# Moving the convolution's normalisation to later merge pieces in a two-layer decoder step

**Profiler page.** One profiled execution on the slowest core, in us unless ns is written; L12 is line 12 of the kernel. 1 busy time (PEld: TensorE's weight loads), 2 busy tenths in 40 slices (PEclk: granted clock), 3 DMA queues, 4 the chain that ended last, 5 costly groups with the idle time before them and its releaser, 6 DMA issues.

```text
span 2236.9 us, 31355 instructions
## 1 busy us (share of the span) xinstructions
PE 1631.0 (73%) x10944; PEld 1069.0 (48%) x10944; DVE 1567.8 (70%) x4170; ACT 656.0 (29%) x1647; POOL 721.5 (32%) x660
## 2 busy tenths in 40 slices
PE   9999987788797477878788647766999853334334
PEld 9866675566675055554433415543887610000002
DVE  4464269988766667877775577787876686776775
ACT  3121232421414242432132323342223332322222
POOL 0000056332232433342222234531323254454443
PEclk9999998899898588999899757876999865555556
DMA  9699899999899999999999999999999999999997
GB/s 338 250 385 402 335 406 420 384 418 400 327 410 419 422 420 421 422 412 422 421 390 421 421 421 414 409 393 396 420 417 421 409 400 421 422 421 421 422 421 317
DMA packets 127773, 895.56 MB, mean 400 GB/s; under 512 B 16096, under 2 KB 16928, under 8 KB 20480
## 3 DMA queue, kind: packets, MB, share of 16 engines
q0 software_dynamic: 83232, 604.02, 65.6%
q1 hardware_dynamic: 44384, 289.54, 32.1%
HBM read 885.39 MB, written 8.11 MB: 399 GB/s over the span
## 4 chain that ended last, share of the span: by engine, by line
PE 33%; DMA 28%; DVE 24%; issue 4%; ACT 4%; DVEq 3%; POOL 3%; SPq 0%; POOLq 0%; ACTq 0%
DMA uv<-uv_in,idx_u 22%; PE bank L1797 14%; DVE uv L1672 11%; PE bank L2109 5%; PE bank L2453 4%; DMA ring<-w_in 4%; DVE yB L1143 3%; PE bank L1803 3%; POOL uv L611 2%; DMA ring<-cache_in 2%; POOL merged L638 1%; ACT L675 1%; DVEq L1138 1%; ACT diag L1036 1%; DVE x L1695 1%
## 5 line engine op out<-in xcount | busy, mean ns | idle before, releaser
L611 POOL DMA_INDIRECT uv<-uv_in,idx_u x574 | 652.1, 1136 | 1294.5 <-PE bank L2453 634.1
L1672 DVE CUSTOM_DVE_ANT_0 uv<-uv,xrep 128x1024 f32<-128x1024 f32 x576 | 687.4, 1231 | 217.0 <-DMA uv<-uv_in,idx_u 209.6
L2453 PE MATMUL bank<-uv,diag 128*32 128x512 f32 x2176 | 393.0, 803 | 476.2 <-ACT diag L1036 470.3
L1797 PEld LDWEIGHTS bank<-xnT,ring 128*128 128x128 f32 x3168 | 434.5, 202 | 77.4 <-issue 68.3
L1797 PE MATMUL bank<-xnT,ring 128*128 128x160 f32 (+1 forms) x3168 | 456.2, 304 | 1.1 <-DMA ring<-w_in 1.0
L675 ACT ACTIVATE pick<-pick 128x2 f32<-128x2 f32 (+1 forms) x315 | 66.9, 213 | 1053.3 <-DVE pick L1672 1052.5
L2453 PEld LDWEIGHTS bank<-uv,diag 128*32 128x32 f32 x2176 | 49.4, 122 | 663.3 <-ACT diag L1036 598.0
L1143 DVE SCALAR_TENSOR_TENSOR yB<-ext_p,small,yB 128x128 f32<-128x128 f32 x960 | 275.2, 348 | 19.5
L675 ACT ACT_TABLE_LOAD x137 | 175.8, 1283 | 2.4
L1036 ACT ACTIVATE diag<-gated_fold,pick 128x32 f32<-128x32 f32 x574 | 153.1, 314 | 9.8 <-ACT pick L675 0.5
L2109 PE MATMUL bank<-ring,xnT 128*128 128x512 f32 x192 | 88.3, 615 | 0.0
(11 more groups left out here) (323 smaller groups left out, 1848.0 us busy)
## 6 DMA issues: line engine op xcount, KB each, us to landing
ring<-w_in SPq DMA_DIRECT2D x211, 1024.0 KB
uv<-cache_in SPq DMA_DIRECT2D x16, 1024.0 KB, 9.6
ring<-cache_in SPq DMA_DIRECT2D x16, 1024.0 KB
uv<-uv_in,idx_u POOLq DMA_INDIRECT x578, 13.9
uv<-w_in SPq DMA_DIRECT2D x4, 1024.0 KB, 10.3
ring<-w_in SPq DMA_DIRECT2D x6, 512.0 KB, 4.7
ext_s<-state_in SPq DMA_DIRECT2D x2, 1088.0 KB, 14.0
convs_out<-ext_s SPq DMA_DIRECT2D x2, 1088.0 KB, 24.7
```

Of the source, the lines that this page charges most:

```text
L611: nc.gpsimd.indirect_dma_start(out=uvbuf[2 * b + i], out_offset=None, in_=uv_in, in_offset=bass.IndirectOffsetOnAxis(ap=ids[:, c:c + 1], a ...
L1672: ins = V.tensor_tensor_reduce(out=u, in0=u, in1=xrep[gg % 2][:, :], scale=1.0, scalar=0.0, op0=ALU.mult, op1=ALU.add, accum_out=hid[:, c: ...
L1797: ins = MM(out, w[:, k, P * b:P * (b + 1)], rhs(k), start=k == 0, stop=k == KB - 1)
L2453: ins = MM(vbank[gg % 2][c:c + 32, :], diag[:, t % 4, i], uvbuf[2 * b + i][:, D + 512 * n:D + 512 * (n + 1)], start=first, stop=last)
```

**Starting point.**

- median of 3 runs: 2237.77 us (2236.97 to 2237.89)
- profiled execution, its own time: 2238.65 us
- its span in the trace: 2236.9 us
- busy share PE / DVE / ACT / POOL: 73% / 70% / 29% / 32%
- moved by DMA: 895.56 MB, mean 400 GB/s
- chain that ended last, by engine: PE 33%, DMA 28%, DVE 24%

**Reference program.**

```python
def _mixing_sublayer(x, mem_k, mem_v, conv_past, w):
    ...
    y_a, vn = _spatial_gate(gelu(u_a), gelu(v_a), w['a_ws'], w['a_bs'], w['a_ln_g'], w['a_ln_b'])
    glu = val_b * jax.nn.sigmoid(gate_b)
    ext = jnp.concatenate([conv_past, glu], axis=1)
    c = _causal_depthwise(ext, w['b_conv_w'], w['b_conv_b'])             # 31 taps
    y_b = jax.nn.silu(_layernorm(c, w['b_ln_g'], w['b_ln_b']))           # over 1024 channels
    y_m = _mem_attend(q_m, mem_k, mem_v)
    merged = (sigmoid(gl_a) * (y_a @ w['w_o_a']) + sigmoid(gl_b) * (y_b @ w['w_o_b'])
              + sigmoid(gl_m) * (y_m @ w['w_o_m']))
    return x + merged @ w['w_out'], vn, new_conv

def _peer(xn, wq, keys, u_tab, v_tab):
    ...
    hid = gelu(einsum('bd,bhkd->bhk', xb, u_tab[eid]))
    return einsum('bhk,bhkd->bd', g * hid, v_tab[eid])
```

**Modification.** In the odd portions the channel sum `csum` comes after piece 13 and no longer after piece 11. The sum of squares `csq` comes after piece 14 and no longer after piece 13, and Silu on ScalarE after the Tanh of piece 15 and no longer after that of piece 14. Pieces 16 to 23 read the outcome as before. The 62 steps of taps are dealt out anew: in portion 1 two steps ahead of the statistics of `va` and three in pieces 0 to 2 go away, and pieces 8 to 13 take 4, 4, 4, 3, 3, 3 (before: 4 in each of 8 to 11); in portion 3 pieces 8 to 13 take 2 each (before: 3 in each of 8 to 11).

```diff
@@ parts(m), the places of an odd portion
-        out += some("mg", 3 * h / 2, 9) + some("mg", h, 10, 11) + [("csum", 2.5)] + some("mg", h, 12, 13) + [("csq", 2.5)] + some("mg", h, *range(14, 24))
+        out += some("mg", 3 * h / 2, 9) + some("mg", h, 10, 11, 12, 13) + [("csum", 2.5)] + some("mg", h, 14) + [("csq", 2.5)] + some("mg", h, *range(15, 24))
@@ ScalarE
-                    yield from gates(8, 12)
+                    yield from gates(8, 14)
                     yield from squares()
-                    yield from gates(12, 14)
+                    yield from gates(14, 15)
                     yield from root()
-                    yield from gates(14, 15)
+                    yield from gates(15, 16)
                     swish()
-                    yield from gates(15, 24)
+                    yield from gates(16, 24)
@@ VectorE
                     yield place["va3"]
-                    if m == 1:
-                        conv(2)
@@ VectorE
                     taps = 1 if m in CACHED else 2
-                    yield from gated(0, 3, taps)
+                    yield from gated(0, 3, 1)
                     yield from norm_v_gain()
                     yield from gated(3, 5, taps)
                     yield from norm_v_bias()
                     yield from gated(5, 8, taps)
                     yield from spatial()
-                    yield from gated(8, 12, 3 if m in CACHED else 4)
+                    yield from gated(8, 11, 2 if m in CACHED else 4)
+                    yield from gated(11, 14, 2 if m in CACHED else 3)
                     conv(2 * CONV_W)
                     yield from centre()
-                    yield from gated(12, 14, 0)
+                    yield from gated(14, 15, 0)
                     yield from norm_c()
-                    yield from gated(14, 24, 0)
+                    yield from gated(15, 24, 0)
@@ TensorE
-                    yield from gated(10, 12, yMA)
+                    yield from gated(10, 14, yMA)
                     yield from sum_c()
-                    yield from gated(12, 14, yMA)
+                    yield from gated(14, 15, yMA)
                     yield from sum_squares()
-                    yield from gated(14, 16, yMA)
+                    yield from gated(15, 16, yMA)
```

**After the run.** About level: a run takes 0.20% more time than it did.

The changed kernel is slower: 2240.74 us median of 14 runs (2239.24 to 2245.98) beside 2237.2 us of the kernel before (2232.71 to 2240.71), ratio 1.0020 with a 95% interval of 1.0012 to 1.0027, some 2.7 to 6 us. The forecast was 2234 us, faster.

The account below looks back on a forecast made before the run. VectorE was taken to pace portion 1's stage around the channel sum. Of 8.90 us overlapped, 2 to 3 us stay against some 6 us of later taps, plus one or two: 4 us less, 2234 us, between 2227 and 2240.

Parts of the forecast that it names:

- VectorE paces the stage around the sum: Portion 1, 540 to 570 us: VectorE busy for 26.82 of 30 us, TensorE for only 16.23, DMA share down to 0.84.
- the moved taps: Five tap steps of about 1.2 us moved into pieces 11 to 13: VectorE ends its taps some 6 us later.
- TensorE's two pieces would fill its 7.5 us of waiting at the channel sum: Portion 1: TensorE does pieces 12 and 13, 8.90 us of products, while VectorE finishes the taps.
- 8.90 us of products counted as gain: Products of pieces 12 and 13, now ahead of portion 1's sum; about 2 to 3 us of them stay.
- one or two for the work taken away early: Five tap steps taken away before, two just ahead of the statistics, may return one or two us more.
- 4.8 us of lost transfer time: DMA share of 0.84 from 540 to 570 us in portion 1; this lost time bounds the gain.
- portion 3 would neither gain nor lose: The same stage in portion 3 holds DMA at 1.01, 421 GB/s, so removing a wait there should bring nothing.
- Silu would not bind: Silu ends at 598.55 us, its first reader starts at 607.88 us; one piece less, half of 8.90 us, fits.
- The prediction's way to the slower side: Moved taps hold back gathers, Silu then stalls pieces 16 and 17: some 5 us more, 2243 us; slower overall 0.15.

**Why the prediction was wrong.**

**The main cause.** The kernel became slower because the change moved five of portion 1's 62 tap steps out of earlier work, two ahead of the statistics and three in merge pieces 0 to 2, into pieces 11 to 13, where VectorE sets the pace. With portion 1 alone changed the kernel took 1.0018 of the kernel before (1.0009 to 1.0027); with the same late sums but these five steps left early it took 0.9991 (0.9982 to 1.0000). The difference, 0.0027 of 2236 us, is 6.0 us (3 to 9 us by the two intervals together), and five steps at the chain's pace of about 1.2 us are 6 us too (an estimate from the starts of their operations). Three more comparisons of late with early steps point the same way: 1.0020 and 1.0007 with both portions changed (3 us), 1.0041 and 1.0011 with Silu also one piece earlier (7 us), and 1.0039 (1.0025 to 1.0052) with the sums left where they were (9 us).

The traces show where. With the five steps late, the dot products of pairs 0 to 20 of portion 0 took 143.3 to 144.2 us in four traces, with them early 145.3 to 147.6 us in five: the lighter earlier work does save 3 us. From pair 20 to pair 44 it is lost again with more: with late sums 196.4 to 199.8 us for 191.6 to 195.5 us, with the sums left where they were 204.2 us for 194.1 and 195.9 us. From 540 to 640 us DMA ran at 330 to 351 GB/s with the steps late and at 355 to 367 with them early.

**That VectorE paces the stage around the sum: right.** It is busy for 26.82 of 30 us from 540 to 570 us before and 27.89 after. The prediction counted the moved taps at 6 us, and that term is about what they cost.

**That TensorE's two pieces would fill its 7.5 us of waiting at the channel sum: right as a wait, small as time.** The wait fell from 7.5 us to 3.1 us with the change and to 1.9 us with the taps left early. But TensorE then waits at the next thing that VectorE has to deliver: its waits for the diagonal blocks, which ScalarE can scale only behind VectorE's dot products, grew from 13.9 to 20.5 us from 540 to 625 us, and to 18.1 us with portion 1 alone changed and its taps left early. Both waits together were 21.4 us before, 23.6 us after and 20.0 us in that kernel. One of them in the changed kernel, right ahead of the sum, with ScalarE's own wait for VectorE (start, us, line, what, idle time before it):

```profile
573.89 0.20 ACT L675 ACTIVATE pick<-pick 128x2 f32<-128x2 f32 x1 [5.54 <-DVE pick L1671]
...
574.71 1.94 PE L2452 MATMUL bank<-uv,diag 128*32 128x512 f32 x8 [4.00 <-ACT diag L1036]
```

So even with the taps left early only about 2 us of the whole came of it (0.9991 of 2236 us, with an interval that touches 1). What is gained up to the sum is missing behind it. With late sums and early taps pairs 32 to 36 took 35.0 to 35.1 us in three traces (37.2 and 37.9 us with portion 1 as before), but pairs 36 to 44, from the sum to the reading of Silu, 59.9 to 60.4 us (57.2 us in all three kernels with early sums in portion 1): together 94.9 to 95.5 us for 94.3 and 95.1 us. A likely reason, not tested by itself: before, pieces 12 and 13 ran while VectorE centred and ScalarE squared; now one piece lies between the two sums.

**The step that failed: 8.90 us of products counted as gain.** The prediction set 6 us of moved taps against 8.90 us of products that run ahead of the sum, kept 2 to 3 us, added one or two for the work taken away early, and forecast 4 us less. The gain was never the 8.90 us that move, but what the filled wait is worth, about 2 us (0 to 4 by its interval), since most of the wait came back at the diagonal blocks; the 6 us stood against that. The one or two us for the lighter earlier work were not kept either: the 3 us that pairs 0 to 20 saved were gone by pair 44. The prediction also bounded its gain by 4.8 us of lost transfer time, from a DMA share of 0.84 over 30 us; by bytes, 323 of 421 GB/s, the loss there was 7.0 us, but such a bound does not say how much of it a change wins.

**That portion 3 would neither gain nor lose, since its DMA is full at the sum: wrong by some 2 us.** Portion 3 alone changed took 1.0009 (1.0000 to 1.0018), at the edge of what the timing resolves; the traces bear it out. The DMA engines stay at 420 GB/s around the sum, but the end of that mixing, 1760 to 1820 us, fell from 391 to 377 GB/s (373 with portion 3 alone changed, 393 with portion 1 alone changed and its taps early). From the gather of pair 174 to the last one the three traces with portion 3's sums late, and Silu as in the change, take 651.4 to 652.0 us, the four with its sums early 648.3 to 649.4 us. Why this starves DMA some 100 us behind the sum was not isolated, nor whether the later sum or the tap steps, spread over six pieces for four in the same runs, do it.

**That Silu would not bind: right for its own readers, but it holds up another one.** In portion 1 of the changed kernel Silu ended at 605.49 us and its first reader started at 612.53 us. But on ScalarE a diagonal block stands behind Silu and its two table loads (the second load starts at 605.51 us, the block at 607.04 us), and TensorE needs that block first: it waits 4.75 us for it in portion 1 (1.94 us at the same place before). A table load takes 1283 ns in this profile (137 of them, 175.8 us). The Trainium skill (ScalarE: Activation LUTs, What ACT_TABLE_LOAD costs) gives about 1283 ns for the load itself and about 1380 ns of drain beside it. The trace agrees on the load and shows no such drain: Silu starts 1.29 us after the start of its load. Still, Silu's place is not the cause of the loss: with Silu one piece earlier the kernel took 1.0041 (1.0027 to 1.0056), and with the taps left early too 1.0011, beside 1.0007 with Silu left late.

**Sum.** Late sums in portion 1 bring about 2 us, the tap move takes about 6 us, portion 3 about 2 us: 6 us slower, against 2.7 to 6 us measured; each part is known to 2 or 3 us at best. The range, 2227 to 2240 us, missed the 2240.74 us by a little. The prediction's way to the slower side, 2243 us, was that the moved taps hold back gathers and Silu then stalls pieces 16 and 17: the first half is what the runs show, a stall on Silu as a cause they do not.

**What to carry to other kernels.**

When a change moves a reduction later so that one engine's wait is filled, list what is moved into that stage on the engine that paces it, and count it in full; the gain is at most the wait, not the work that slides into it, and less where the waiting engine then meets the same slow engine at its next input (here 7.5 us of wait fell to 1.9 us and brought about 2 us). An engine that was lightened earlier need not shorten the whole, since the next bottleneck can take the lead back: look at the busy shares of the stage where the work ends up, and keep movable work where that engine has slack. Look behind the reduction too: with fewer independent pieces between the links of a dependent chain, the time won before it can be lost there (the likely reason for the 3 us lost here).

**What the runs showed of the hardware.**

Executions with the same work up to that point had their first gather between 281.9 and 284.4 us, so 2 us of difference between two traces can lie ahead of the change. Intervals between events inside the trace repeated better in some places, 57.2 us for pairs 36 to 44 in all three kernels with portion 1's sums early, but not everywhere: pairs 20 to 32 took 96.7, 96.8 and 100.0 us in three kernels with the same work there. A full DMA share at the place of a change does not make the change free: portion 3's loss came some 100 us after the sum, where DMA was no longer full.

A table load on ScalarE takes 1283 ns, and the operation behind it starts 1.29 us after the load does.
